# Three token tiles of values with the weight as the stationary side, and window keys cut 320 + 320, in a hybrid decoder layer

## The chip, the cores and the metric

One Trainium2 chip, 8 cores, no traffic between them: each core computes 128 of the 1,024 output rows and does for itself the work over the earlier tokens that its rows need. The metric is the device time in microseconds of the slowest core. PE is TensorE, ACT is ScalarE, DVE is VectorE, POOL is GpSimd, SP issues the transfers.

## The reference

A decoder layer with 1,024 tokens and width 1,024 in float32. What matters here is the first projection and what the attention branch takes from it:

```python
h = rms_norm(x, norm_mix_pre[i])
proj = h @ w_in[i]
(r_q, r_k, r_v, r_g, n_q, kc, vc, ks_, vs_, kw, vw, n_g, m_g) = jnp.split(proj, offsets, axis=-1)
ret = retention(...)                 # r_q, r_k, r_v: 8 heads, chunks of 128 tokens
nsa = nsa_attention(...)             # 16 query heads in 2 groups: compressed (kc, vc),
                                     # selected (ks_, vs_) and sliding-window (kw, vw) branches
mix = (g_a * ret + g_b * nsa) @ w_out[i]
x = x + rms_norm(mix, norm_mix_post[i])
# then the SwiGLU FFN (w_ffn_in, w_ffn_out) and the per-layer input gate (w_ple, w_ple_gate)
```

`vs_` (selected values) is 2 groups of 64 columns, needed for all 8 token tiles of 128 tokens. `vw` and `kw` (2 groups of 64 and of 96 columns) are needed for the last 5 tiles only, the 512-token window and the core's own tile: 640 tokens.

## The kernel before

Each product of float32 matrices is made of three products of parts (`mm3`, L306 to L308): both sides are split into a high part and the rest, and high x high, high x low and low x high are summed in a PSUM bank. Each of the three is a weight load of the stationary side (LDWEIGHTS, the PEld rows) and a matmul that streams the moving side past it.

Weights arrive through one stream (`WeightStream`): SP loads unit after unit into a ring of stages, ACT copies a unit to its high part (L287, `w_hi`), DVE makes the low part (L295, `w_lo`), and there are four pairs of such parts, so that the split of unit u waits until PE has used unit u - 4 (semaphore `used`). There is no planner: the order on each engine is the order in which the code is written out, phase by phase, and engines meet at semaphores only.

The phases are key sums, own retention, keys and values, attention, and the tail (output projection, FFN, gate). The change is in the third, `KeysAndValues`.

**Values.** Four weight units hold two 128-row slices k each; a slice has 304 columns: 128 of `vs_`, 128 of `vw`, 48 of gates. The stationary side is the token tile of `h` (transposed activations, 128 x 1,024 for each slice), the moving side the weight: 128 columns for tiles 0 to 2, which need `vs_` alone, 256 for tiles 3 to 6, 304 for tile 7. Tile t has its sums in PSUM bank t. PE passes twice over the four units, first for tiles 0 to 3 (banks 0 to 3), then, after `o_out` and `nq_out`, for tiles 4 to 7. In between and after, ACT (L860) and DVE (L912) take the results out of the banks as high and low parts, scaled by the norm of each token, which is a scalar for each partition since tokens lie on the partitions. ACT's order: values of tiles 0 to 3, splits of the first three key units, values of tiles 4 to 7, gates. DVE's order: values of tiles 0 to 3, `vector_last` (eight operations L687 of the retention branch), the three low parts of key units, values of tiles 4 to 7.

**Keys.** Four key units follow with the weight stationary and 512 tokens of `h` moving, in banks 2n and 2n + 1 for unit n. The wait on `v_low` ahead of each half says that the values have left that bank. Then come the compression products (L1018, L1024), and, on either side of L1024, the window keys of the two groups (`window_keys`): 96 weight columns stationary, 640 tokens moving as 512 and then 128, each over 8 slices. DVE takes them out (`kw`, L943), ACT makes the high part (L884, `kw_hi`), DVE the low part (L947, `kw_lo`), PE turns the queries (L1033), and SP waits for the last `kw_lo` before it loads the distance tables of the attention (L1140).

Of the kernel before, what the change touches and what calls it, by code (L numbers as in the profile page):

```python
# [22 lines left out]
P = 128  # L23
# [723 lines left out]

class KeysAndValues:
    FIRST = NT - WT
    KW_COLS = (slice(0, HALF), slice(HALF, WKEYS))  # L750
    HID_K, HID_V, MAP_K, MAP_V = 4, 5, 7, 4
    HPB = 4

    def __init__(self, K, A, ret):
        self.K, self.A, self.nc, self.ret = K, A, K.nc, ret
        sem = K.nc.alloc_semaphore
        x, z, h = AT["x"], AT["z"], AT["h"]
        K.v_sel = K.place("v_sel", [P, NT, NG, 2 * DV], F32R, z + 18)
        K.v_win = K.place("v_win", [P, WT, NG, 2 * DV], F32R, z + 26)
        K.kw_hi, K.kw_lo = K.pair("kw", [DK, NG, WKEYS + NB], z + 31)  # L760
        self.ks = K.place("ks", [DK, NG, SEQ], F32, z + 42.25)
        K.vcmp = K.place("v_cmp", [P, NG, 2 * DV], F32R, z + 54.5)
        K.gate = K.place("branch_gate", [P, 3 * NH], F32, z + 56.8125)

        self.kc = K.place("kc", [DK, NG, CMP_STRIDE, CMPC], F32, x)
        self.kw = K.place("kw", [DK, NG, WKEYS], F32, x)
        self.vc = K.place("vc", [P, NG, CMP_STRIDE // 2, CMPC], F32, x + 8.375)
        self.w1k = K.place("w1k", [DK, CMP_LEN, DK], F32, x + 12.75)
        self.w1v = K.place("w1v", [P, CMP_LEN // 2, DV], F32, x + 24.75)
        self.w2k, self.w2v = K.place("w2k", [DK, DK], F32, x + 28.75), K.place("w2v", [DV, DV], F32, x + 29.125)  # L770
        self.gk, self.gv = K.place("gelu_k", [DK, NG, NCMP], F32, x + 29.375), K.place("gelu_v", [DV, NG, NCMP], F32, x + 29.875)
        self.bias = K.place("pe_bias", [P, 2], F32, x + 30.375)
        self.pe_k, self.pe_v = K.place("pe_k", [DK, CMP_LEN], F32, x + 30.5), K.place("pe_v", [P, CMP_LEN // 2], F32, x + 30.75)
        K.ks_hi, K.ks_lo = K.pair("ks_split", [DK, NG, SEQ], h)
        K.q_hi, K.q_lo = K.pair("nq_split", [DK, NH, P], h + 16)
        self.valued, self.v_high, self.v_low = sem("valued"), sem("v_high"), sem("v_low")
        self.gated, self.masked = sem("gated"), sem("gate_masked")
        self.half0, self.keyed, self.kw_high, self.kw_low = sem("keys_half0"), sem("keys_out"), sem("kw_high"), sem("kw_low")
        self.kw_out, K.kw_low = sem("kw_out"), self.kw_low
        self.pe_copied, self.hidden = sem("pe_copied"), sem("cmp_hidden")  # L780
        self.loaded, self.zeroed = sem("cmp_loaded"), sem("cmp_zeroed")
        self.biased, self.active = sem("cmp_biased"), sem("cmp_active")
        self.mapped, self.high, self.low = sem("cmp_mapped"), sem("cmp_high"), sem("cmp_low")
        self.ks_high, self.ks_low = sem("ks_high"), sem("ks_low")
        self.q_turned, self.q_high, self.q_low = sem("nq_turned"), sem("nq_high"), sem("nq_low")
        S = K.S
        (self.v0, self.v1), (self.k0, self.k1) = (units_of(S, n) for n in ("values", "keys"))
        self.w0, self.w1 = units_of(S, "kw")
        K.kv_masked, K.kv_low, K.kv_ks_low, K.kv_q_low, K.kv_mapped, K.kv_q_turned =\
            self.masked, self.low, self.ks_low, self.q_low, self.mapped, self.q_turned  # L790

        self.copies = [2 * sum(len(p) for _, p in KEY_UNITS[:n]) for n in range(len(KEY_UNITS) + 1)]
        self.jobs = []
        for t in range(NT):
            self.jobs.append((t, K.v_sel[:, t], K.ps[:, t, 0:VS_W]))
            if t >= self.FIRST:
                self.jobs.append((t, K.v_win[:, t - self.FIRST], K.ps[:, t, VW_AT:VW_AT + VS_W]))
        self.done = [sum(1 for j in self.jobs if j[0] <= t) for t in range(NT)]
        self.hid_k = K.ps[0:DK, self.HID_K, 0:NG * CMPN].rearrange("p (g n) -> p g n", g=NG)
        self.hid_v = K.ps[0:DV, self.HID_V, 0:NG * CMPN].rearrange("p (g n) -> p g n", g=NG)  # L800
        self.out_k = K.ps[0:DK, self.MAP_K, 0:NG * NCMP]
        self.out_v = K.ps[0:NCMP, self.MAP_V, 0:NG * DV]
        self.cmp_cols = slice(WKEYS, WKEYS + NCMP)

    def kw_bank(self, g, h):
        return self.K.ps[0:DK, 2 * g + h, 0:HALF if h == 0 else WKEYS - HALF]

    def q_bank(self, b):
        return self.K.ps[0:DK, b, :]
# [42 lines left out]
    def scalar(self, act):  # L852
        nc, K, S = self.nc, self.K, self.K.S
        groups = lambda ap: ap.rearrange("p (g e) -> p g e", g=NG)

        def values(tiles):
            for t, dst, src in self.jobs:
                if t in tiles:
                    act.wait_ge(*((self.valued, t + 1) if t < PAST else (S.used, self.v1)))
                    nc.scalar.activation(dst[:, :, 0:DV], groups(src), ACT.Copy, scale=K.rstd[:, t:t + 1]).then_inc(self.v_high, 1)  # L860

        for u in range(self.v0, self.v1):
            S.split_high(act, u + 1)
        self.ret.scalar_late(act)
        values(range(HB))
        for u in range(self.v0, self.v1):
            S.split_high(act, u + S.PAIRS)
        values(range(HB, NT))
        nc.scalar.activation(K.gate[:], K.ps[:, PAST, GATE_AT:GATE_AT + 3 * NH], ACT.Sigmoid, scale=K.rstd[:, PAST:NT])\
            .then_inc(self.gated, 1)  # L870
        act.wait_ge(self.loaded, 16 * 6)
        for src, dst in self.pe_parts():
            nc.scalar.activation(dst, src, ACT.Copy).then_inc(self.pe_copied, 1)
        for u in range(self.k0, self.k1):
            S.split_high(act, u + S.PAIRS)
        for g, u in enumerate(range(self.w0, self.w1)):
            S.split_high(act, u + S.PAIRS)
            act.wait_ge(self.biased, 1 + g)
            hidden, active, rows = ((self.hid_k, self.gk, DK), (self.hid_v, self.gv, DV))[g]
            nc.scalar.activation(active[:], hidden[:, :, 0:NCMP], ACT.Gelu_apprx_tanh, bias=self.bias[0:rows, g:g + 1])\  # L880
                .then_inc(self.active, 1)
            for h in range(2):
                act.wait_ge(self.kw_out, 2 * g + h + 1)
                nc.scalar.activation(K.kw_hi[:, g, self.KW_COLS[h]], self.kw[:, g, self.KW_COLS[h]], ACT.Copy).then_inc(self.kw_high, 1)  # L884

        act.wait_ge(self.zeroed, 3)
        act.wait_ge(self.mapped, 1)
        nc.scalar.activation(K.kw_hi[:, :, self.cmp_cols], self.out_k.rearrange("p (g n) -> p g n", g=NG), ACT.Copy).then_inc(self.high, 1)
        for g in range(NG):
            for b in range(2 * g, 2 * g + 2):  # L890
                act.wait_ge(self.q_turned, b + 1)
                for j in range(self.HPB):
                    i = self.HPB * b + j
                    nc.scalar.activation(K.q_hi[:, i, :], self.q_bank(b)[:, j * P:(j + 1) * P], ACT.Copy, scale=QSCALE[i])\
                        .then_inc(self.q_high, 1)
            nc.scalar.activation(K.ks_hi[:, g, :], self.ks[:, g, :], ACT.Copy).then_inc(self.ks_high, 1)
            if g == 0:
                act.wait_ge(self.mapped, 2)
                nc.scalar.activation(K.vcmp[0:NCMP, :, 0:DV], self.out_v.rearrange("p (g n) -> p g n", g=NG), ACT.Copy)\
                    .then_inc(self.high, 1)  # L900

    def vector(self, dve):
# [13 lines left out]
        for u in range(self.v0, self.v1):  # L916
            S.split_low(dve, u + 1)
        self.ret.vector_late(dve)
        values(range(HB))
        self.ret.vector_last(dve)  # L920
        for u in range(self.v0, self.v1):
            S.split_low(dve, u + S.PAIRS)
# [42 lines left out]
    def tensor(self, pe):  # L965
        nc, K, S = self.nc, self.K, self.K.S


        def values(u, i, k, half):
            for t in range(HB * half, HB * half + HB):  # L970
                toks = slice(t * P, (t + 1) * P)
                n = VALUE_W if t == PAST else 2 * VS_W if t >= self.FIRST else VS_W
                m = mm3(nc, K.ps[:, t, 0:n], (K.h_hi[:, k, toks], K.h_lo[:, k, toks]),
# [6 lines left out]
        for u in range(self.v0, self.v1):  # L980
            pe.wait_ge(S.low_made, u + 1)
            for i, k in enumerate(S.U.cut[u][1]):
                values(u, i, k, 0)
        pe.wait_ge(K.o_out, RH)
        pe.wait_ge(K.nq_out, 3)
        for u in range(self.v0, self.v1):
            for i, k in enumerate(S.U.cut[u][1]):
                m = values(u, i, k, 1)
            m.then_inc(S.used, 1)


        def project(u, out, width, toks, k):
# [3 lines left out]
        for n, u in enumerate(range(self.k0, self.k1)):  # L996
            pe.wait_ge(S.low_made, u + 1)
            for h in range(2):
                pe.wait_ge(self.v_low, self.done[2 * n + h])
                for k in range(NK):  # L1000
                    m = project(u, K.ps[:, 2 * n + h, :], P, halves[h], k)
                m.then_inc(self.half0 if h == 0 else S.used, 1)
# [795 lines left out]
```

## Time and profile before

| | before |
|---|---|
| time of two runs | 530.64 and 525.71 us, median 528.18 |
| profiled execution | 525.71 us, its span on the slowest core 523.8 us |
| spans of the eight cores | 517.9 to 523.8 us, mean granted TensorE clock 0.988 to 0.995 |
| PE busy | 485.9 us, 93% of the span, 2,588 matmuls |
| PEld busy | 408.4 us, 78% |
| DVE, ACT, POOL busy | 361.2, 315.2, 64.8 us |
| chain that ended last | PE 67%, DVE 14%, DMA 7%, ACT 7%, issue 4% |
| moved by DMA | 90.86 MB, 173 GB/s over the span |

Busy time of PE comes from modelled ends of pipelined matmuls: neighbours overlap, so the cost of a matmul in a stream is read from the distance between two starts, not from the duration shown. The span is that of the slowest core, core 2 here; all rows shown further down are of that core and that execution.

### The profile page before, as it was taken

To read this page: it belongs to the slowest core of one execution; us is meant where nothing else is said; L and a number is where in the kernel's file an instruction comes from. 1 tells how busy PE (TensorE), PEld (TensorE's weight loads), DVE (VectorE), ACT (ScalarE), POOL (GpSimd) and SP (SyncE) were. 2 spreads that over 40 slices of the span, in tenths; PEclk is the share of its full clock that TensorE was granted. 3 is DMA by queue.
4 is the path that set the end of the run, shared out by engine and by line. 5 is a ranking of instruction groups with operands and counts; after the bars stand their busy time and mean duration, and the time that the engine had idled before them with its cause. 6 is when DMAs were issued, how large, how long until landed. Compare 5 with 4: busy or idle time off the path is not lost.

```text
span 523.8 us, 7056 instructions; the slowest of 8 cores (517.9 to 523.8 us)
## 1 busy us (share of the span) xinstructions
PE 485.9 (93%) x2588; PEld 408.4 (78%) x2588; DVE 361.2 (69%) x535; ACT 315.2 (60%) x492; POOL 64.8 (12%) x74
## 2 busy tenths in 40 slices
PE   0999999999899999999899999999887899999976
PEld 0888788898699888887678888888765678888855
DVE  2710854357754545224889999999987899999976
ACT  3671544346732410113897898788664788788874
POOL 0003000200010000000621511411401700000011
PEclk9999999999999999999999999999997999999999
DMA  7994000397892311000813334753309999999981
GB/s 203 325 319 162 1 1 1 81 299 207 268 288 112 121 40 41 0 3 12 297 41 120 122 122 137 245 197 115 122 6 300 328 331 332 320 328 333 324 288 41
DMA packets 27667, 90.86 MB, mean 173 GB/s; under 512 B 3728, under 2 KB 4368, under 8 KB 27536
## 3 DMA queue, kind: packets, MB, share of 16 engines
q1 hardware_dynamic: 27632, 90.40, 53.6%
q8 instruction: 21, 0.34, 0.3%
q14 instruction: 14, 0.11, 0.1%
HBM read 89.86 MB, written 0.52 MB: 173 GB/s over the span
## 4 chain that ended last, share of the span: by engine, by line
PE 67%; DVE 14%; DMA 7%; ACT 7%; issue 4%; POOL 1%; SPq 0%; DVEq 0%; ACTq 0%; POOLq 0%
PE ps L306 19%; PE ps L307 19%; PE ps L308 19%; DMA stage<-in_weights 7%; DVE w_lo L295 4%; PE ps L1332 3%; ACT w_hi L287 3%; DVE probs_t_lo L1269 2%; DVE probs L1256 2%; PE ps L1344 2%; PE ps L1345 2%; PE ps L1018 1%; DVE probs L1264 1%; ACT probs L1206 1%; ACT probs_t_hi L1218 1%
## 5 line engine op out<-in xcount | busy, mean ns | idle before, releaser
L295 DVE TENSOR_TENSOR w_lo<-stage,w_hi 128x1024 fp32r<-128x1024 f32 (+2 forms) x146 | 179.5, 1259 | 30.9 <-ACT w_hi L287 28.2
L287 ACT ACTIVATE w_hi<-stage 128x1024 fp32r<-128x1024 f32 (+2 forms) x146 | 149.7, 1046 | 72.1 <-PE ps L308 59.8
L306 PE MATMUL ps<-w_hi,h_hi 128*128 128x512 f32 (+3 forms) x176 | 63.6, 361 | 13.4 <-DVE w_lo L295 13.4
L307 PE MATMUL ps<-w_lo,h_hi 128*128 128x512 f32 (+3 forms) x176 | 62.7, 356 | 0.0
L308 PE MATMUL ps<-w_hi,h_lo 128*128 128x512 f32 (+3 forms) x176 | 62.6, 356 | 0.0
L306 PE MATMUL ps<-w_hi,own_t_hi 128*128 128x512 f32 x120 | 48.8, 406 | 3.7 <-DVE w_lo L295 3.1
L306 PEld LDWEIGHTS ps<-w_hi,h_hi 128*128 128x128 f32 x176 | 33.9, 193 | 18.2 <-DVE w_lo L295 14.4
L308 PE MATMUL ps<-w_hi,own_t_lo 128*128 128x512 f32 x120 | 47.3, 394 | 0.0
L307 PE MATMUL ps<-w_lo,own_t_hi 128*128 128x512 f32 x120 | 47.3, 394 | 0.0
L1218 ACT ACTIVATE probs_t_hi<-ps 128x512 fp32r<-128x512 f32 x56 | 32.4, 596 | 16.3 <-PE ps L1345 10.2
L1269 DVE TENSOR_TENSOR probs_t_lo<-ps,probs_t_hi 128x512 fp32r<-128x512 f32 x56 | 37.0, 684 | 3.4 <-ACT probs_t_hi L1218 3.1
L1332 PE MATMUL ps<-ident,probs 128*128 128x128 f32 x224 | 32.7, 274 | 5.8 <-DVE probs_t_lo L1269 4.1
L1206 ACT ACTIVATE probs<-probs,least 128x640 f32<-128x640 f32 (+2 forms) x48 | 36.9, 772 | 1.0 <-DVE least L1256 0.9
L308 PEld LDWEIGHTS ps<-w_hi,h_lo 128*128 128x128 f32 x176 | 33.7, 192 | 4.6
L307 PEld LDWEIGHTS ps<-w_lo,h_hi 128*128 128x128 f32 x176 | 33.9, 192 | 3.8
L306 PE MATMUL ps<-h_hi,w_hi 128*128 128x512 f32 (+2 forms) x96 | 35.3, 367 | 0.0
L308 PE MATMUL ps<-h_hi,w_lo 128*128 128x512 f32 (+2 forms) x96 | 35.2, 367 | 0.0
L307 PE MATMUL ps<-h_lo,w_hi 128*128 128x512 f32 (+2 forms) x96 | 35.2, 366 | 0.0
L1332 PEld LDWEIGHTS ps<-ident,probs 128*128 128x128 f32 x224 | 25.5, 140 | 9.3 <-issue 5.2
L306 PEld LDWEIGHTS ps<-w_hi,own_t_hi 128*128 128x128 f32 x120 | 22.9, 191 | 11.6 <-DVE w_lo L295 4.3
L479 DVE TENSOR_TENSOR x_split_lo<-x_rows,x_split_hi 128x512 fp32r<-128x512 f32 x14 | 9.6, 691 | 26.8 <-ACT x_split_hi L427 26.8
L308 PEld LDWEIGHTS ps<-w_hi,own_t_lo 128*128 128x128 f32 x120 | 22.8, 190 | 5.0
(219 smaller groups left out, 990.4 us busy)
## 6 DMA issues: line engine op xcount, KB each, us to landing
stage<-in_weights SPq DMA_DIRECT2D x140, 512.0 KB, 10.9
x_rows<-in_x SPq DMA_DIRECT2D x8, 512.0 KB, 14.2
x_turned<-in_x_t SPq DMA_DIRECT2D x7, 512.0 KB, 11.0
stage<-in_weights SPq DMA_DIRECT2D x4, 304.0 KB, 5.2
w1k<-in_w_k SPq DMA_DIRECT2D x1, 1152.0 KB, 9.4
stage<-in_weights SPq DMA_DIRECT2D x2, 384.0 KB, 7.5
x_turned<-in_x_t SPq DMA_DIRECT2D x2, 256.0 KB, 7.0
dmat<-in_consts SPq DMA_DIRECT2D x1, 512.0 KB, 5.4
```

Source lines behind the costliest of these rows:

```text
L287: self.nc.scalar.activation(self.hi[u % self.PAIRS][:, 0:self.U.width(u)], self.stage(u), ACT.Copy)\
L295: self.nc.vector.tensor_tensor(self.lo[u % self.PAIRS][:, 0:w], self.stage(u), self.hi[u % self.PAIRS][:, 0:w].bitcast(F32), ALU.subtract)\
L306: nc.tensor.matmul(out, a[0], b[0], start=start, stop=False)
L307: nc.tensor.matmul(out, a[0], b[1], start=False, stop=False)
L308: return nc.tensor.matmul(out, a[1], b[0], start=False, stop=stop)
L1206: m = nc.scalar.activation(e[:, hh, a:a + size], e[:, hh, a:a + size], ACT.Exp, bias=self.least[:, slot, b, hh:hh + 1], scale=-1.0, accum_ ...
L1218: nc.scalar.activation(self.t_hi[:, i % 2, :], K.ps[:, 4 + i % 2, :], ACT.Copy).then_inc(self.high, 1)
L1256: m = nc.vector.tensor_tensor_reduce(e[:, hh, a:a + size], src, d[:], SLOPE[2 * pair + hh], 3e38, ALU.add, ALU.min, self.least[:, slot, b, ...
L1269: nc.vector.tensor_tensor(self.t_lo[:, i % 2, :], K.ps[:, 4 + i % 2, :], self.t_hi[:, i % 2, :].bitcast(F32), ALU.subtract)\
L1332: m = nc.tensor.transpose(K.ps[:, 4 + i % 2, col:col + P], self.E[pair % 2][:, hh, a:a + P], K.ident[:])
L1344: nc.tensor.matmul(self.O, v, self.t_hi[:, i % 2, cols], start=(n == 0 and c == 0), stop=False)
L1345: m = nc.tensor.matmul(self.O, v, self.t_lo[:, i % 2, cols], start=False, stop=(n == NBATCH - 1 and c == 1))
```

## The change

Tiles 0 to 2 are computed with the weight's 128 `vs_` columns stationary and their 384 tokens moving, into bank 0 as values x tokens. The result is copied by ACT to a new tile in SBUF (`early`), turned back by three PE transposes into bank 1, after the second unit of the second pass, and taken out from there as before. On ACT and DVE the values of tile 3 now come ahead of those of tiles 0 to 2; the first keys wait for all three to have left bank 1. The window keys are cut at 320 of 640 tokens.

```diff
-    KW_COLS = (slice(0, HALF), slice(HALF, WKEYS))
+    KW_COLS = (slice(0, WKEYS // 2), slice(WKEYS // 2, WKEYS))
...
+    EARLY_BANK, TURNED_BANK = 0, 1
...
+        self.early = K.place("v_early", [P, self.FIRST * P], F32, z + 44.5)
...
-        for t in range(NT):
-            self.jobs.append((t, K.v_sel[:, t], K.ps[:, t, 0:VS_W]))
+        for t in [*range(self.FIRST, HB), *range(self.FIRST), *range(HB, NT)]:
+            src = K.ps[:, t, 0:VS_W] if t >= self.FIRST else K.ps[:, self.TURNED_BANK, t * P:(t + 1) * P]
+            self.jobs.append((t, K.v_sel[:, t], src))
...
-        self.done = [sum(1 for j in self.jobs if j[0] <= t) for t in range(NT)]
+        self.done = {j[0]: n + 1 for n, j in enumerate(self.jobs)}
+        self.done.update((t, self.done[self.FIRST - 1]) for t in range(self.FIRST))
...
-        return self.K.ps[0:DK, 2 * g + h, 0:HALF if h == 0 else WKEYS - HALF]
+        return self.K.ps[0:DK, 2 * g + h, 0:WKEYS // 2]
... (ACT)
-                    act.wait_ge(*((self.valued, t + 1) if t < PAST else (S.used, self.v1)))
+                    if t < self.FIRST:
+                        act.wait_ge(self.early_turned, 1)
+                    elif t < PAST:
+                        act.wait_ge(self.valued, t - self.FIRST + 1)
+                    else:
+                        act.wait_ge(S.used, self.v1)
...
-        values(range(HB))
+        act.wait_ge(self.early_valued, 1)
+        nc.scalar.activation(self.early[:], K.ps[:, self.EARLY_BANK, 0:self.FIRST * P], ACT.Copy).then_inc(self.early_out, 1)
+        values(range(self.FIRST, HB))
+        values(range(self.FIRST))
... (DVE)
-        values(range(HB))
+        values(range(self.FIRST, HB))
+        values(range(self.FIRST))
... (PE)
+        early = slice(0, self.FIRST * P)
+
+        def early_values(u, i, k):
+            return mm3(nc, K.ps[:, self.EARLY_BANK, early], S.pair(u, slice(i * VALUE_W, i * VALUE_W + VS_W)),
+                       (K.h_hi[:, k, early], K.h_lo[:, k, early]), k == 0, k == NK - 1)
...
-                values(u, i, k, 0)
+                m = early_values(u, i, k)
+                if k == NK - 1:
+                    m.then_inc(self.early_valued, 1)
+                values(u, i, k, range(self.FIRST, HB))
...
-                m = values(u, i, k, 1)
+                m = values(u, i, k, range(HB, NT))
             m.then_inc(S.used, 1)
+            if u == self.v0 + 1:
+                pe.wait_ge(self.early_out, 1)
+                for t in range(self.FIRST):
+                    toks = slice(t * P, (t + 1) * P)
+                    m = nc.tensor.transpose(K.ps[:, self.TURNED_BANK, toks], self.early[:, toks], K.ident[:])
+                m.then_inc(self.early_turned, 1)
...
-                pe.wait_ge(self.v_low, self.done[2 * n + h])
+                pe.wait_ge(self.v_low, self.done[max(2 * n + h, self.FIRST - 1)])
```

## Rows read from the trace of the kernel before

**Rows 1.** Stretches: us, busy (instructions) of PE, PEld, DVE, ACT, POOL, clock, DMA, GB/s
```profile
150.00:176.00 26.00, 26.00 (x212) 25.60 (x211) 11.66 (x38) 10.40 (x25) 2.60 (x7) 1.00 0.54 185
176.00:217.00 41.00, 41.00 (x182) 33.95 (x182) 18.78 (x25) 4.60 (x10) 0.00 (x0) 1.00 0.12 39
217.00:246.00 29.00, 28.32 (x210) 24.30 (x209) 7.65 (x15) 6.47 (x15) 0.00 (x0) 1.00 0.01 2
...
420.00:505.00 85.00, 83.52 (x378) 68.27 (x376) 77.13 (x75) 69.90 (x77) 1.30 (x2) 1.00 0.99 328
```

**Rows 2.** PE in order of time, first pass, one slice: start, us, operation
```profile
157.60 0.23 PE L306 MATMUL ps<-w_hi,h_hi 128*128 128x128 f32 x1
157.66 0.27 PE L307 MATMUL ps<-w_lo,h_hi 128*128 128x128 f32 x1
...
158.55 0.33 PE L306 MATMUL ps<-w_hi,h_hi 128*128 128x256 f32 x1
158.72 0.28 PE L307 MATMUL ps<-w_lo,h_hi 128*128 128x256 f32 x1
...
158.96 0.22 PE L306 MATMUL ps<-w_hi,h_hi 128*128 128x128 f32 x1
```

**Rows 3.** PE, second pass, tile 7 and the matmul after it
```profile
162.75 0.30 PE L306 MATMUL ps<-w_hi,h_hi 128*128 128x304 f32 x1
...
163.17 0.28 PE L306 MATMUL ps<-w_hi,h_hi 128*128 128x256 f32 x1
```

**Rows 4.** PE, first key unit, the weight stationary, 512 tokens moving
```profile
174.25 0.39 PE L306 MATMUL ps<-h_hi,w_hi 128*128 128x512 f32 x1
...
174.93 0.39 PE L306 MATMUL ps<-h_hi,w_hi 128*128 128x512 f32 x1
```

**Rows 5.** PE, window keys, group 0: second and last wide, fourth and last narrow
```profile
224.58 0.39 PE L307 MATMUL ps<-h_lo,w_hi 128*96 128x512 f32 x1
...
229.69 0.40 PE L308 MATMUL ps<-h_hi,w_lo 128*96 128x512 f32 x1
...
230.15 0.25 PE L306 MATMUL ps<-h_hi,w_hi 128*96 128x128 f32 x1
...
231.85 0.25 PE L308 MATMUL ps<-h_hi,w_lo 128*96 128x128 f32 x1
```

**Rows 6.** The chain that ended last: four transposes of the attention
```profile
301.22 0.44 PE ps L1332 x4
```

**Rows 7.** ACT in order of time: values of tiles 0 to 3, splits of key units
```profile
160.80 1.45 ACT L860 ACTIVATE v_sel<-ps,rstd 128x128 fp32r<-128x128 f32 x4 [7.62 <-PE ps L308]
...
164.91 1.06 ACT L287 ACTIVATE w_hi<-stage 128x1024 fp32r<-128x1024 f32 x1 [2.41 <-PE ps L308]
...
170.85 1.06 ACT L287 ACTIVATE w_hi<-stage 128x1024 fp32r<-128x1024 f32 x1 [1.91 <-PE ps L308]
```

**Rows 8.** DVE in order of time: vector_last and the first key unit
```profile
163.06 2.13 DVE L687 TENSOR_SCALAR ret_o<-ret_o,gn_mv,gn_rstd 128x128 f32<-128x128 f32 x8
166.01 1.23 DVE L295 TENSOR_TENSOR w_lo<-stage,w_hi 128x1024 fp32r<-128x1024 f32 x1 [0.81 <-ACT w_hi L287]
```

**Rows 9.** The chain, 243 to 251 us, behind the last window keys
```profile
243.66 0.70 DVE kw L943
...
245.05 0.90 DVE kw_lo L947 x2
...
246.39 3.34 DMA d_cmp<-in_consts
```

**Rows 10.** Tile kw: durations ns min/median/max, starts, forms
```profile
L943 DVE TENSOR_TENSOR kw<-ps,rstd_row x4: 275/481/686, 232.1 to 244.3; 96x512 f32<-96x512 f32 x2, 96x128 f32<-96x128 f32 x2
```

**Rows 11.** Stretches as in Rows 1, at the norm behind the output projection
```profile
398.00:400.00 2.00, 0.00 (x0) 0.00 (x0) 1.15 (x3) 0.67 (x1) 1.34 (x2) 0.84 0.86 289
400.00:406.00 6.00, 5.22 (x15) 3.74 (x16) 4.50 (x9) 0.80 (x3) 0.00 (x0) 0.50 0.98 295
```

**Rows 12.** Stretches as in Rows 1, between the attention and the tail
```profile
380.00:393.00 13.00, 10.91 (x58) 8.71 (x57) 10.72 (x18) 8.51 (x13) 0.00 (x0) 1.00 0.03 10
```

More of the change, by code:

```diff
@@ L775, in __init__ @@
         K.q_hi, K.q_lo = K.pair("nq_split", [DK, NH, P], h + 16)
+        self.early = K.place("v_early", [P, self.FIRST * P], F32, z + 44.5)
+        self.early_valued, self.early_out, self.early_turned = sem("early_valued"), sem("early_out"), sem("early_turned")
         self.valued, self.v_high, self.v_low = sem("valued"), sem("v_high"), sem("v_low")
@@ L966, in tensor, with values @@
         nc, K, S = self.nc, self.K, self.K.S
-        def values(u, i, k, half):
-            for t in range(HB * half, HB * half + HB):
+        early = slice(0, self.FIRST * P)
+        def early_values(u, i, k):
+            return mm3(nc, K.ps[:, self.EARLY_BANK, early], S.pair(u, slice(i * VALUE_W, i * VALUE_W + VS_W)),
+                       (K.h_hi[:, k, early], K.h_lo[:, k, early]), k == 0, k == NK - 1)
+        def values(u, i, k, tiles):
+            for t in tiles:
                 toks = slice(t * P, (t + 1) * P)
```

## The prediction

> **What bounds the kernel now.** I first read the page: TensorE is busy for 93% of the span and makes 67% of the chain of waits. That is an average over stages, so I cut the span into stretches. From 150 to 246 us, the stage that the change touches, PE has no gap but one of 0.7 us at its very end (28.32 of 29 us busy), while the low part of the last window keys is made [rows 1]. The weight loads are busy for 25.6 of 26 us during the values, and for 34 of 41 during the keys [rows 1]. What PE saves here is saved in this stage, unless the saving uncovers something. DVE and ACT are under half busy here [rows 1].
>
> Then I read the stage matmul by matmul, by the distance from start to start. One slice of the first pass takes 158.96 - 157.60 = 1.36 us: nine matmuls of 128 columns (tiles 0 to 2, three each) in 0.95 us and three of 256 (tile 3) in 0.41 us [rows 2]. The narrow ones follow each other at (158.55 - 157.66)/8 = 0.111 us. With 256 columns the distance is (158.96 - 158.72)/2 = 0.12 us, behind one long step of 0.17 at the change of shape; so twice the columns cost almost nothing more. With 304 columns it is 0.42/3 = 0.140 [rows 3], with 512 and the weight stationary 0.68/3 = 0.227 [rows 4]. Below some 256 columns the loads set the pace, above it the columns do. With only 96 stationary columns the narrow ones come at (231.85 - 230.15)/20 = 0.085 and the wide ones at (229.69 - 224.58)/22 = 0.232 [rows 5], which fits: a smaller load, the same streaming.
>
> **The change, part by part.**
>
> First pass. Per slice, nine matmuls at 128 columns become three at 384. No row has 384. From 304 to 512 columns the distance grows by 0.087 over 208, so 384 gives 0.140 + 80 x 0.087/208 = 0.173. The close bounds are 0.170 (three quarters of 0.227) and 0.177 (0.140 x 384/304); the far ones, by the nearest rows on either side, are 0.140 and 0.227. Tile 3 now follows a wide matmul and loses its long step: 3 x 0.12 = 0.36. A slice is 0.519 + 0.36 = 0.88 instead of 1.36, so 0.48 is saved, times 8 slices **3.9 us** (3.85). Far bounds: 3 x 0.140 gives 4.6, 3 x 0.227 gives 2.6.
>
> Transposes. Three, at 0.44/4 = 0.11 [rows 6]: **0.33 us** on PE, in the middle of the second pass. The wait ahead of them is for ACT's copy out of bank 0, asked for at the end of the first pass and needed 5.9 us later (two units of the second pass, each (170.85 - 164.91)/2 = 2.97 [rows 7]). ACT sat idle for 7.62 us before its first value copy [rows 7], so the copy, about 0.6 us, is hidden. Queued behind that wait on PE are the last two units. If ACT's cover were gone, PE would pay the copy, 0.6. Bounds 0 to 0.6, I take 0.33.
>
> ACT and DVE behind them. This is the new chain, and it needs a clock. The keys began at 174.25 - 0.69 = 173.56, one triple ahead of the row shown [rows 4], so the second pass began four units earlier, at 161.68. With 3.85 saved it begins at 157.8, its second unit ends at 163.75, the transposes with their drain at about 164.3. ACT's in-order queue holds the splits of key units 1 to 3 behind the three value copies. Four such copies took 1.45 [rows 7], three about 1.0: 164.3 to 165.2. Split of key unit 1 (1.06 [rows 7]): to 166.25. It was at 164.91 to 165.97, so it is hardly later on the clock, but PE is now 3.5 us ahead. DVE: its three low parts of values end at about 166.1, then `vector_last`, 2.13 us [rows 8], to 168.2, then the low part of key unit 1, 1.23 us [rows 8], to 169.5. PE comes to the keys at 157.8 + 11.9 + 0.33 = 170.0. So it waits for nothing, by **0.5 us**. That is thin: before, the low part was ready at 167.24 and PE came at 173.56. Later key units are far from it, since PE spends 48 x 0.227 = 10.9 us in each. The key weights themselves have landed: at 164.91 the split waited for PE, not for DMA [rows 7]. The stages come free some 2 us later on the clock than before; the DMA queue is next to idle from 176 to 246 us [rows 1], so I cost that at nothing.
>
> Window keys. Per group and slice a triple at 512 and one at 128 become two triples at 320. From 304 columns, 0.140 + 16 x 0.087/208 = 0.147, and the 96-column rows lie 0.002 to 0.005 above the others at 512, so 0.149. Before: 0.232 + 0.085 = 0.317 a pair; after 0.298. Times 24 pairs and 2 groups: **0.9 us**. Bounds: 320/512 of 0.232 is 0.145, gain 1.3; a straight line from 0.085 at 128 to 0.232 at 512 gives 0.1585, gain 0.
>
> Behind the last window keys stands the chain `kw`, `kw_hi`, `kw_lo` twice, from 243.66 to 245.95 [rows 9]. The halves become equal: DVE takes 0.275 us for 128 and 0.686 for 512 [rows 10], so 0.48 for 320, ACT about as much, and the chain is 4 x 0.48 = 1.9 with the handovers 2.0, against 2.29. The table transfers start by as much earlier [rows 9], but the ACT queue, full here with the query splits, gains only about 0.1. I take **0.2 us**, between 0 and 0.3.
>
> The sum is 3.9 - 0.33 + 0.9 + 0.2 = **4.65 us**.
>
> Does it reach the end? The tail streams weights with DMA at 0.99 [rows 1], so a gain inside the tail would be worth little. Ours lies ahead of it: between attention and tail DMA is at 0.03 [rows 12], so the stream begins when the program frees its stages and moves forward with the rest. I take all of it.
>
> The Trainium skill, "TensorE: Matmul & The Clock Gate", section "Back-to-back issue gap", gives a sustained spacing of about 81 ns at 128 columns and 131 ns at 512. By an estimate from that page, 384 columns would take 114 ns and 320 columns 106 ns; the first pass would save only 8 x (9 x 81 - 3 x 114) ns = 3.1 us and the window keys nothing, as 131 + 81 = 2 x 106. The trace does not agree at either end, 0.111 and 0.227 us here [rows 2, 4], and the measurement decides.
>
> **The rivals.**
>
> *Straight line.* The cost grows evenly with the columns, with no flat part under 256. Then 384 costs 0.111 + 256 x 0.116/384 = 0.188, a slice saves 1.36 - 0.564 - 0.36 = 0.44, 3.5 in all; the window keys save nothing. 3.5 - 0.33 + 0.1 = 3.3 us. Against it stands the 256-column distance of 0.12, where the line would have 0.150. 522.4 us. The rule of the Trainium skill told above would have it nearly so. The chance is 0.08.
>
> *Keys late, a little.* The 0.5 us margin is worked out over six steps on two engines. If the chain runs 1 to 3 us longer and the clock holds, 0.5 to 2.5 go off the gain: 521.6 to 523.6. Chance 0.09.
>
> *Lost in the tail.* The tail is paced by memory, and DMA makes 7% of the chain of waits. If the stream's end did not move with its start, nothing would be gained: 525.7. Against it is the pause ahead of it [rows 12]. Chance 0.08.
>
> *Slower: a stall that drops the clock.* Place: PE ahead of the first key unit, waiting for its low part. At the norm PE does nothing from 398 to 400 us, and the clock is at 0.50, the 1.2 GHz level, from 400 to 406 [rows 11]; 6 us at half speed lose 3 us of work. A stall in front of the keys that drops the clock likewise costs its own length and 3 us: it decides from a stall of 1.65 us on with the fall, of 4.65 without. Were the key chain 3.5 us later than my clock has it, PE would stall 3.0: 3.0 + 3.0 - 4.65 = 1.35 slower, 527.1 us. For it: `early_turned` stands in front of ACT's whole queue. Against: every step of that chain has its row. Chance 0.04.
>
> **How the numbers follow.** The forecast has a chance of 0.71. The sum stands against the profiled execution, 525.71: 521.1, a span of 519.2. The median of the two runs lies 2.5 higher, at 528.18, and would give 523.5. I put the number at 522.0, nearer to the execution whose rows I used. Low end: the far bounds (4.6 and 1.3 instead of 3.9 and 0.9) give 5.8 us, 519.9, less 1.4 for runs that differ: 518.5. High end: the no-gain case, 525.7, plus 1.8 for the same: 527.5. Over 2%, about what a measurement of this kernel can tell from no change, is 10.5 us. No case reaches it either way; what I leave is for what I did not see: faster 0.03, within 0.94, slower 0.03.
>
> **What would show it.** First pass: 24 matmuls of 128x384 at a distance of 0.17, the pass over in some 7.0 us instead of 10.9. Three transposes with PE not waiting. No wait of PE for `w_lo` ahead of the first key unit. Window keys at 0.15 for 320 tokens, 7.2 us a group. The start of the attention 4.6 us earlier and the same distance at the end. Wrong would be a PE wait at the first key unit, a 384-column distance over 0.18, or a gain at 246 us that is gone at the end.

## The result, and the profile after

| | before | changed |
|---|---|---|
| median | 527.42 us (10 runs, 525.5 to 530.64) | 523.08 us (11 runs, 521.32 to 524.69) |
| ratio to before, 95% interval | | 0.9915, 0.9892 to 0.9938 |
| profiled execution | 525.71, span 523.8 | 521.73, span 519.9 |
| spans of the cores | 517.9 to 523.8 | 513.3 to 519.9 |

The change gives 0.85% with an interval of 0.6 to 1.1%, or 4.5 us of 527.4 (3.3 to 5.7). A difference under 2% is called no change here; the interval itself leaves out 1, so the kernel is faster by less than that. 522.0 was forecast within 518.5 to 527.5, and a gain of 4.65 us. In some executions of every kernel the cores of one die show a lower clock and the time is some per cent longer; they are left out of all ratios and of the medians given with them. In two later comparisons the changed kernel had 0.9905 (0.9873 to 0.9938) and 0.9916 (0.9894 to 0.9938).

The page of the changed kernel, the head, the busy times and the clock:

```profile
span 519.9 us, 6967 instructions; the slowest of 8 cores (513.3 to 519.9 us)
...
PE 484.2 (93%) x2543; PEld 409.5 (79%) x2543; DVE 360.0 (69%) x535; ACT 314.5 (60%) x493; POOL 65.0 (12%) x74
...
PEclk9999999999999999999899999999997999999989
```

PE has 45 matmuls fewer, 48 gone and 3 transposes come, and is busy for less than 2 us less. That row can't show a gain of 4 us, because it counts overlapping durations. Of the clock the page has three dips where before had one: near 400 us as before, near 250 us, which is looked into below, and a small one near 500 us, which is not.

The starts of the matmuls show it. PE in order of time, core 2, the first matmul of the first pass, its last slice, and the first matmul of the second pass (start, us, operation):

```profile
149.95 0.42 PE L306 MATMUL ps<-h_hi,w_hi 128*128 128x384 f32 x1
...
156.21 0.34 PE L306 MATMUL ps<-h_hi,w_hi 128*128 128x384 f32 x1
156.38 0.34 PE L307 MATMUL ps<-h_lo,w_hi 128*128 128x384 f32 x1
156.56 0.34 PE L308 MATMUL ps<-h_hi,w_lo 128*128 128x384 f32 x1
156.74 0.28 PE L306 MATMUL ps<-w_hi,h_hi 128*128 128x256 f32 x1
...
157.09 0.28 PE L306 MATMUL ps<-w_hi,h_hi 128*128 128x256 f32 x1
```

A slice is 157.09 - 156.21 = 0.88 us, where [rows 2] have 1.36. The 384-column distance is (156.74 - 156.21)/3 = 0.177, and the long step at the change of shape is gone. The whole pass, from its first matmul to the first of the second pass, takes 157.09 - 149.95 = 7.14 us. Before it took 161.68 - 150.71 = 10.97:

```profile
150.71 0.30 PE L306 MATMUL ps<-w_hi,h_hi 128*128 128x128 f32 x1
...
161.68 0.28 PE L306 MATMUL ps<-w_hi,h_hi 128*128 128x256 f32 x1
```

The transposes of the changed kernel and the start of its keys:

```profile
163.03 0.49 PE L1017 MATMUL ps<-ident,v_early 128*128 128x128 f32 x3
163.27 0.36 PE L306 MATMUL ps<-w_hi,h_hi 128*128 128x256 f32 x1
...
169.16 0.30 PE L308 MATMUL ps<-w_hi,h_lo 128*128 128x304 f32 x1
169.30 0.39 PE L306 MATMUL ps<-h_hi,w_hi 128*128 128x512 f32 x1
```

From 163.03 to the keys at 169.30 it is 6.27 us for two units of 2.97 and three transposes, which leaves 0.33 for them. PE goes from the values into the keys at the usual distance, 0.14 us: it waits for nothing. What the keys would wait for, DVE and ACT of the same core:

```profile
163.56 0.88 ACT L870 ACTIVATE v_sel<-ps,rstd 128x128 fp32r<-128x128 f32 x3 [5.62 <-PE ps L1017]
164.32 2.02 ACT L287 ACTIVATE w_hi<-stage 128x1024 fp32r<-128x1024 f32 x2
```

```profile
164.47 0.87 DVE L925 SCALAR_TENSOR_TENSOR v_sel<-ps,rstd,v_sel 128x128 fp32r<-128x128 f32 x3 [5.89 <-ACT v_sel L870]
165.25 2.14 DVE L687 TENSOR_SCALAR ret_o<-ret_o,gn_mv,gn_rstd 128x128 f32<-128x128 f32 x8
167.30 3.50 DVE L295 TENSOR_TENSOR w_lo<-stage,w_hi 128x1024 fp32r<-128x1024 f32 x3
```

The first of the three low parts is ready at 167.30 + 1.23 = 168.5, and PE comes at 169.3: a margin of 0.8 us.

Window keys, second and last of one group:

```profile
220.25 0.31 PE L307 MATMUL ps<-h_lo,w_hi 128*96 128x320 f32 x1
...
226.94 0.31 PE L308 MATMUL ps<-h_hi,w_lo 128*96 128x320 f32 x1
```

That is 6.69 us over 46 steps, 0.1455 us each, against 0.232 and 0.085 in [rows 5].

**A ruler for the stage.** The cores reach this stage at different times (146.5 to 151.0 us before), so a stretch is better than a clock time: from ACT's first copy of the retention output (L642) to DVE's first attention scores. The tiles' rows of core 0 have both starts ("x to y" behind the durations). Before:

```profile
L642 ACT ACTIVATE ret_o<-ps,consts x8: 361/382/412, 150.5 to 152.2; 128x128 f32<-128x128 f32 x8
L1256 DVE CUSTOM_DVE_ANT_0 probs<-ps,d_win x16: 808/822/825, 249.5 to 360.3; 128x640 f32<-128x640 f32 x16
```

Changed:

```profile
L642 ACT ACTIVATE ret_o<-ps,consts x8: 362/385/415, 148.7 to 150.4; 128x128 f32<-128x128 f32 x8
L1285 DVE CUSTOM_DVE_ANT_0 probs<-ps,d_win x16: 809/822/827, 242.9 to 353.7; 128x640 f32<-128x640 f32 x16
```

249.5 - 150.5 = 99.0 us before, 242.9 - 148.7 = 94.2 after: 4.8 us. Six of eight cores have 99.0 before and six have 94.2 after. The exceptions are 99.3 and 99.6 before, 95.2 and 95.7 after; they are looked into below. The others are called the quiet cores. All experiments are read with this ruler first, since it is good to 0.1 us where whole times spread by 3 and more. It ends at the first scores, so it does not show what becomes of a gain later.

### The profile page after: what moved, and what is told of

It reads as the page before. It is cut to its first block, busy times and chain, and to the rows that moved or that the text cites. A ratio compares the mean times of both kernels' runs of the same rounds, so it can differ in the third digit from the quotient of the medians.

```text
span 519.9 us, 6967 instructions; the slowest of 8 cores (513.3 to 519.9 us)
## 1 busy us (share of the span) xinstructions
PE 484.2 (93%) x2543; PEld 409.5 (79%) x2543; DVE 360.0 (69%) x535; ACT 314.5 (60%) x493; POOL 65.0 (12%) x74
## 4 chain that ended last, share of the span: by engine, by line
PE 70%; DVE 13%; ACT 6%; DMA 5%; issue 3%; POOL 1%; SPq 0%; DVEq 0%; ACTq 0%; POOLq 0%
PE ps L306 20%; PE ps L307 20%; PE ps L308 20%; DVE w_lo L295 4%; DMA stage<-in_weights 4%; PE ps L1361 3%; DVE probs_t_lo L1298 2%; DVE probs L1285 2%; PE ps L1373 2%; ACT w_hi L287 2%; PE ps L1374 2%; PE ps L1047 1%; DVE probs L1293 1%; DMA x_turned<-in_x_t 1%; ACT probs L1235 1%
## 5 line engine op out<-in xcount | busy, mean ns | idle before, releaser
L306 PE MATMUL ps<-w_hi,h_hi 128*128 128x512 f32 (+2 forms) x152 | 56.9, 375 | 12.7 <-DVE w_lo L295 12.7
L307 PE MATMUL ps<-w_lo,h_hi 128*128 128x512 f32 (+2 forms) x152 | 56.1, 369 | 0.0
L308 PE MATMUL ps<-w_hi,h_lo 128*128 128x512 f32 (+2 forms) x152 | 55.9, 368 | 0.0
L306 PEld LDWEIGHTS ps<-w_hi,h_hi 128*128 128x128 f32 x152 | 29.2, 192 | 17.4 <-DVE w_lo L295 13.6
L306 PE MATMUL ps<-h_hi,w_hi 128*128 128x512 f32 (+2 forms) x104 | 37.6, 361 | 0.0
L307 PE MATMUL ps<-h_lo,w_hi 128*128 128x512 f32 (+2 forms) x104 | 37.5, 360 | 0.0
L308 PE MATMUL ps<-h_hi,w_lo 128*128 128x512 f32 (+2 forms) x104 | 37.5, 360 | 0.0
L308 PEld LDWEIGHTS ps<-w_hi,h_lo 128*128 128x128 f32 x152 | 29.1, 192 | 4.7
L307 PEld LDWEIGHTS ps<-w_lo,h_hi 128*128 128x128 f32 x152 | 29.2, 192 | 3.8
```

What stands on the lines that cost most here:

```text
L306: nc.tensor.matmul(out, a[0], b[0], start=start, stop=False)
L307: nc.tensor.matmul(out, a[0], b[1], start=False, stop=False)
L308: return nc.tensor.matmul(out, a[1], b[0], start=False, stop=stop)
```

## The experiments

| kernel | stretch on quiet cores | whole time, ratio to before |
|---|---|---|
| before | 99.0 | |
| changed | 94.2 | 0.9915, 0.9905, 0.9916 |
| window keys only | 97.7 | 0.9983 (0.9957 to 1.0009) |
| values only | 95.5 | 0.9918 (0.9900 to 0.9936) |
| turned, but narrow | 98.0 | 527.29 us in one execution, before 527.64 |
| window keys 384 + 256 | 94.2 to 94.3 | 523.26, before 527.64 |
| transposes one unit later | 96.6 | 525.73, before 527.64 |
| transposes behind the last unit | 101.1 to 102.5 | 531.87, before 527.64 |
| tables early | 94.2 on all cores | 0.9897 and 0.9893 |

**The two parts by themselves.** First the window keys alone, in the kernel before:

```diff
-    KW_COLS = (slice(0, HALF), slice(HALF, WKEYS))
+    KW_COLS = (slice(0, WKEYS // 2), slice(WKEYS // 2, WKEYS))
...
-        return self.K.ps[0:DK, 2 * g + h, 0:HALF if h == 0 else WKEYS - HALF]
+        return self.K.ps[0:DK, 2 * g + h, 0:WKEYS // 2]
```

> The kernel before with nothing but the window keys cut 320 + 320. Measure: the stretch from ACT's first retention copy (L642) to DVE's first attention scores on the quiet cores, 99.0 us before and 94.2 us after. Theory (the gain is the sum of PE distances): 48 pairs lose 0.317 - 0.292 = 0.025 us each = 1.2 us, and the equal halves shorten the copy chain by 0.1 to 0.3: stretch 97.6, whole kernel 1.3 to 1.5 us under before. Rival (straight line in the columns): stretch 98.8 to 99.0, no gain.

Stretch 97.7 us on four cores and 97.8 on one, the other three 98.2 to 98.8: a gain of 1.3. The straight line is out. In the whole time the ratio is 0.9983, 0.9 us, with an interval from 2.3 faster to 0.5 slower: alone, this part can't be told from nothing there. This part also tells the width from the count: before and after, a group has 48 matmuls with 48 weight loads and streams the same 640 tokens. Only the cut differs, and the stage is 1.3 us shorter, so the gain does not need fewer instructions.

Then the values alone, which is the changed kernel with those two edits taken back.

> The changed kernel with the window keys cut 512 + 128 as before: only the values part of the change. Theory: 8 slices x 0.48 = 3.85, less 0.33 for three transposes = 3.5 us: stretch 95.5 us (99.0 before), whole kernel about 3.5 us under before, and the two parts add up to the whole change. Rival (parts interact, for example since PE waits somewhere only with both): the two gains do not add up to 4.8 us of stretch.

Stretch 95.5 to 95.6 on seven cores, 97.2 on one. Its executions gave no ratio, so the kernel was timed again.

> The values part alone once more, as its timing was disturbed. Stretch 95.5 us again, 3.5 us under before in the whole, ratio 0.9935 give or take 0.002; the rival (only both parts together gain) would have 0.997 or more.

The stretch was 95.5 to 95.6 on five cores and 96.6 to 96.9 on the other three, the ratio 0.9918, 4.3 us; expected was 3.5, which lies within the interval (3.4 to 5.3). 3.5 and 1.3 make the 4.8 of the whole change: in the stage the parts add up to 0.1 us. The whole time cannot confirm it: beside this run the full change had 0.9916, no better than the values alone with 0.9918. That the part of the window keys reaches the end is therefore not shown by any whole time.

> The changed kernel once more, as the partner of the next run on one chip. So far the ratio to before was 0.9915 and 0.9905; 0.989 to 0.993 expected.

> The changed kernel again, beside the others on the same chip. Stretch 94.2 us on the quiet cores, ratio to before 0.989 to 0.994.

The stretch is 94.1 to 94.3 on six cores of the one and four of the other.

**Width, or which side is stationary.** The weight stays stationary and the result is copied and turned as in the changed kernel, but each tile is streamed by itself into its own bank:

```diff
-            return mm3(nc, K.ps[:, self.EARLY_BANK, early], S.pair(u, slice(i * VALUE_W, i * VALUE_W + VS_W)),
-                       (K.h_hi[:, k, early], K.h_lo[:, k, early]), k == 0, k == NK - 1)
+            for t in range(self.FIRST):
+                toks = slice(t * P, (t + 1) * P)
+                m = mm3(nc, K.ps[:, t, 0:P], S.pair(u, slice(i * VALUE_W, i * VALUE_W + VS_W)),
+                        (K.h_hi[:, k, toks], K.h_lo[:, k, toks]), k == 0, k == NK - 1)
+            return m
```

The copy to `early` reads the three banks.

> The changed kernel with the weight stationary as there, but each of the three tiles streamed by itself, 128 tokens a matmul, into banks 0 to 2: nine narrow matmuls a slice again, with copy and transposes as changed. It separates the width of the moving side from which side is stationary. Theory (width alone gives the gain, the load of 128 columns at 0.111 us is the floor): the 3.85 us come back, stretch 98.0 us. Rival (which side is stationary matters): stretch under 97.

98.0 us on four cores, 98.1 on one, as the theory had it; the other three have 98.4 to 99.8. It is also what the parts make of the 99.0 before: less 1.3 for the window keys, plus 0.33 for the transposes. PE of core 0, one slice:

```profile
153.27 0.22 PE L306 MATMUL ps<-h_hi,w_hi 128*128 128x128 f32 x1
153.33 0.28 PE L307 MATMUL ps<-h_lo,w_hi 128*128 128x128 f32 x1
...
154.22 0.33 PE L306 MATMUL ps<-w_hi,h_hi 128*128 128x256 f32 x1
154.40 0.28 PE L307 MATMUL ps<-w_lo,h_hi 128*128 128x256 f32 x1
```

(154.22 - 153.33)/8 = 0.111 us and the long step of 0.18 behind them, just as in [rows 2], with the sides exchanged. The gain is in the width alone, and a kernel that only turns pays for the transposes and gets nothing.

**Another cut of the window keys.**

```diff
-    KW_COLS = (slice(0, WKEYS // 2), slice(WKEYS // 2, WKEYS))
+    KW_COLS = (slice(0, 3 * P), slice(3 * P, WKEYS))
```

> The changed kernel with the window keys cut 384 + 256 instead of 320 + 320. Theory (above the floor the distance is a constant of about 0.013 us plus the columns, so every cut above the floor costs the same): 0.173 + 0.119 = 0.292 us a pair, the stretch at 94.2 to 94.4 with the copy chain 0.1 longer. Rival (equal halves are special): stretch 94.8 or more.

94.2 to 94.3 on five cores, 94.5 to 95.5 on the other three. (The slice of the bank is cut to match.) PE of core 0, first group, the last 18 matmuls of the wide part and the 24 of the other:

```profile
218.97 0.34 PE L306 MATMUL ps<-h_hi,w_hi 128*96 128x384 f32 x1
...
221.94 0.34 PE L308 MATMUL ps<-h_hi,w_lo 128*96 128x384 f32 x1
222.11 0.28 PE L306 MATMUL ps<-h_hi,w_hi 128*96 128x256 f32 x1
...
224.82 0.28 PE L308 MATMUL ps<-h_hi,w_lo 128*96 128x256 f32 x1
```

That is 2.97/17 = 0.175 us at 384 columns and 2.71/23 = 0.118 at 256, 0.293 a pair, where two of 320 have 0.291. So it is not the equal halves; it is that neither part is narrow.

**What the keys wait for next.** In the changed kernel `if u == self.v0 + 1` places the transposes. One unit later, `self.v0 + 2`:

> The changed kernel with the three transposes one unit later in the second pass (2.97 us). In the changed kernel the low part of the first key unit is ready at 168.5 us and PE comes at 169.3, a margin of 0.8 us. Theory (the chain transposes, value copies, retention steps, split is what the keys wait for next): PE waits 2.97 - 0.8 = 2.2 us for w_lo ahead of the first key unit, stretch 96.4 us; the clock stays at 1.00. Rival (the margin is not what I read, the split does not hang on the transposes): no wait, stretch 94.2. Second rival: the stall drops the clock and costs 1 to 3 us more.

The waits of PE from 160 to 235 us (total, times, longest) and stretches of core 0:

```profile
PE ps L306 <- DVE w_lo L295: 2.1, 1, 2.1
```

```profile
170.00:174.00 4.00, 4.00 (x18) 3.29 (x19) 4.00 (x10) 3.73 (x10) 0.00 (x0) 1.00 0.68 178
174.00:178.00 4.00, 4.00 (x19) 3.34 (x18) 3.58 (x6) 0.00 (x0) 0.00 (x0) 1.00 0.80 224
```

and of core 1, with the same wait of 2.1:

```profile
170.00:174.00 4.00, 1.91 (x15) 1.66 (x15) 4.00 (x13) 4.00 (x10) 0.00 (x0) 1.00 0.00 0
174.00:178.00 4.00, 4.00 (x11) 3.17 (x12) 4.00 (x10) 3.60 (x10) 0.00 (x0) 0.57 0.75 188
```

All eight cores have this wait of 2.1 us, where 2.97 - 0.8 = 2.2 was expected, so the chain and its margin are as read. The stretch is 96.6 on four cores. On cores 1 and 4 the same wait was followed by a fall of the clock, on core 1 to a mean of 0.57 over the 4 us shown, and the stretch is 98.3: the fall costs 1.7 us more. The two cores left, 96.9 and 97.2, have the clock at 1.00 and a late table (below). Both the theory and the second rival came true, on different cores of one run.

Then two units later, behind the last one, `self.v0 + 3`:

> The changed kernel with the three transposes behind the last unit of the second pass, two units (5.94 us) later. Theory of the slower rival of the prediction: PE stalls 5.94 - 0.8 = 5.1 us, the clock falls to 0.50 and costs up to 3 us more: stretch 99.3 without and up to 102.3 with the fall, so no better than before or worse. Rival: no fall of the clock, 99.3. Other rival: no wait, 94.2.

Waits of PE and stretches, core 6:

```profile
PE ps L306 <- DVE w_lo L295: 5.1, 1, 5.1
```

```profile
171.00:173.00 2.00, 0.00 (x0) 0.00 (x0) 2.00 (x9) 2.00 (x4) 0.00 (x0) 1.00 0.00 0
173.00:179.00 6.00, 4.88 (x12) 3.82 (x13) 6.00 (x13) 4.88 (x15) 0.00 (x0) 0.50 0.56 112
```

PE stands for 5.1 us, then works at 0.50, the 1.2 GHz level, for about 6 us; all eight cores have the same wait, and on all of them the clock falls, during it or behind it. The stretch is 101.1 to 102.5 on the eight cores: 94.2 and 5.1 make 99.3, so the fall costs 1.8 to 3.2 us. All of them are above the 99.0 of before, and the one whole time is 4.2 us slower. So the slower rival of the prediction is a real mechanism. The change stays clear of any wait by where the transposes are, with 0.8 us to spare. One unit later, with a wait of 2.1 us, all eight stretches were still under the 99.0 of before.

**Where the two late cores come from.** In the changed kernel core 2 reached its scores after 95.7 us instead of 94.2. DVE of core 2, the end of the stage:

```profile
242.86 1.67 DVE L971 SCALAR_TENSOR_TENSOR nq_split_lo<-ps,nq_split_hi 96x128 fp32r<-96x128 f32 x8 [0.37 <-ACT nq_split_hi L907]
245.92 0.82 DVE L1285 CUSTOM_DVE_ANT_0 probs<-ps,d_win 128x640 f32<-128x640 f32 x1 [1.40 <-issue]
```

and core 0:

```profile
241.31 1.67 DVE L971 SCALAR_TENSOR_TENSOR nq_split_lo<-ps,nq_split_hi 96x128 fp32r<-96x128 f32 x8 [0.38 <-ACT nq_split_hi L907]
242.89 0.81 DVE L1285 CUSTOM_DVE_ANT_0 probs<-ps,d_win 128x640 f32<-128x640 f32 x1
```

The DMA issues of core 2 (KB, us to landing), and then of core 0:

```profile
d_win<-in_consts SPq DMA_DIRECT2D x1, 320.0 KB, 4.8
d_cmp<-in_consts SPq DMA_DIRECT2D x1, 32.0 KB, 5.2
```

```profile
d_win<-in_consts SPq DMA_DIRECT2D x1, 320.0 KB, 2.7
d_cmp<-in_consts SPq DMA_DIRECT2D x1, 32.0 KB, 2.7
```

One table took 5.2 us to land on core 2 and 2.7 on core 0. "Issue" is time for which the profile shows no releaser; of the two things that DVE waits for there, the scores had been out for over 2 us (their last matmul started at 243.25), so it was the tables: `d_cmp` was issued at 240.59 and landed 5.2 us later, at 245.8, and DVE began at 245.92. The other late core, core 5, fits too: its table took 4.8 us, DVE waited 1.0, and its stretch is 95.2. Behind the late scores PE waited for DVE, and its clock fell. The wait of PE, 240 to 250 us, and the stretch behind it, core 2:

```profile
PE ps L306 <- DVE least L1285: 2.1, 1, 2.1
```

```profile
248.00:252.00 4.00, 4.00 (x13) 3.18 (x13) 2.23 (x8) 2.39 (x7) 1.04 (x2) 0.57 0.99 320
```

The remedy that this points to: the tables wait for the last `kw_lo` since they lie on `kw`. Put `kw` on weights of the compression, which are used up by then, and load the tables once the first compression product is done:

```diff
-        self.kw = K.place("kw", [DK, NG, WKEYS], F32, x)
+        self.kw = K.place("kw", [DK, NG, WKEYS], F32, x + 19.5)
...
-        sp.wait_ge(K.kv_mapped, 2)
-        sp.wait_ge(K.kw_low, 2 * NG)
+        sp.wait_ge(K.kv_hidden, 1)
```

(`kv_hidden` is the semaphore `hidden` that the last matmul of L1047 raises.)

> The changed kernel with the scratch of the window keys placed elsewhere, so that the distance tables of the attention are loaded some 20 us earlier, once the compression product is done, instead of behind the last low part of the window keys. On core 2 of the changed kernel DVE waited 1.40 us for such a table, PE stood for 2.12 us and the clock fell to 0.5 until 252 us; on quiet cores DVE waited for nothing. Theory (a late table is one of the things that make the slowest core slow): quiet cores stay at 94.2, no core is above 94.4 and none has a clock under 0.97 near 250 us; the time falls by 0.5 to 1.5 us against the changed kernel. Rival (the slowest core is made at the end of the weight stream): the stretch evens out but the time stays within 0.3 us of the changed kernel.

Tile `d_win`, core 5:

```profile
L1285 DVE CUSTOM_DVE_ANT_0 probs<-ps,d_win x16: 805/821/826, 242.1 to 352.9; 128x640 f32<-128x640 f32 x16
L1169 SPq DMA_DIRECT2D d_win<-in_consts x1: 328/328/328, 218.0 to 218.0; - x1
```

The load goes out at 218.0 and is needed at 242.1. The stretch is 94.2 on all eight cores, and no core has a clock under 1.00 between 240 and 254 us. 0.9897 (0.9867 to 0.9927) stands beside 0.9905 of the changed kernel in the same comparison, and the medians were 520.0 and 520.7. It was timed once more:

> The kernel with the early tables once more, beside the changed kernel. Its time was 0.9897 of before where the changed kernel had 0.9905, too near to tell. The trace showed the stretch at 94.2 us on all eight cores, against up to 95.6 on three of eight. Theory (the late cores set the time in part): 0.3 to 1.5 us under the changed kernel. Rival (the end of the weight stream picks the slowest core): within 0.3 us of it.

Again 94.2 on eight of eight, and 0.9893 (0.9868 to 0.9918) beside 0.9916, medians 520.9 and 521.8. Over three profiles of the changed kernel eight cores of 24 were above 94.4; over two of this one none of 16. So the lateness is removed, and both comparisons lean to 0.4 and 1.2 us less by the ratios, but the intervals overlap: that the whole time is better is likely and not shown, and the rival, a time within 0.3 us of the changed kernel, is not excluded. Which core is the slowest is also decided elsewhere. From the first scores to the end the cores of this kernel need 272.2 to 274.4 us in one profile and 272.1 to 276.3 in the other; in the changed kernel's first profile it is 272.1 to 276.0. What makes that spread was not tested.

## Why the prediction was right, and where its sizes were off

*First pass, 3.85 us.* On core 2 it takes 7.14 us against 10.97 before: 3.83. The 384-column distance was taken as 0.173 and is 0.177, at the upper close bound. That costs 24 x 0.004 = 0.1 us, and the rest of the slice, 0.35 and not 0.36, gives 8 x 0.01 = 0.08 back: the size of the sum is so close in part by luck.

*Transposes, 0.33.* 0.33 in the rows. The wait ahead of them was covered: ACT's copy took 0.49 us from 156.93 and was needed at 163.0. First pass and transposes together were put at 3.5 and the values-only kernel has 3.5.

*Keys wait for nothing, margin 0.5.* No wait; the margin is 0.8. The two queues hand over more tightly than I summed, each time by 0.1 us or less (ACT's value copies 0.88 and not 1.0, `vector_last` to the low part 2.05 and not 2.13). The experiment with one unit more measured it from the other side, a wait of 2.1, so 2.97 - 2.1 = 0.9.

*Window keys, 0.9.* This term was under-sized: 48 x (0.317 - 0.291) = 1.25 us. I had added 0.002 for the 96-column rows to 0.147, and the distance is 0.1455. An error of 0.007 us in a pair counts 48 times.

*The chain behind them, 0.2.* On core 0 the last matmul of the window keys starts at 242.86 before and 236.31 changed, and DVE's first scores at 249.53 and 242.89: 6.67 and 6.58 us, so the chain gave 0.1. The copies themselves got shorter by more, from 243.15 to 245.42 before and from 236.66 to 238.57 after, 2.27 against 1.91 us, and PE's wait of 0.68 us for `kw_lo` is gone. The scores did not follow, as they come behind the query splits of ACT and DVE; of the two sizes in the prediction, 0.29 for the tables and 0.1 for ACT's queue, the second counts on a quiet core. Over-sized by 0.1, this term takes back part of the 0.35 that the window keys were short: 4.8 us in the stage where 4.65 stood.

*The gain reaches the end.* 4.8 us in the stage and 4.5 (3.3 to 5.7) in the whole. The tail did not swallow it, so the rival "lost in the tail" is out. From the first scores to the end the median core needs 272.8 us before and 274.3, 272.4 and 272.7 in the three profiles of the changed kernel, so the distance is the same in two of three; why the first has 1.5 us more was not looked into. What I had not weighed is that the slowest core was a late one in the profile before and in all three of the changed kernel, though in the two profiles at the head of this document only by 0.2 and 0.1 us over a quiet core. A table that lands late is a chance event in both kernels: before, DVE waited 0.5 and 0.2 us on the two late cores.

*The slower rival's price.* I put the fall of the clock at 3 us and so the turning point at a stall of 1.65 us. With a stall of 2.1 us six cores kept the clock and two lost 1.7 us by it, so that the stage was still faster than before; at 5.1 us it was 1.8 to 3.2. The mechanism was right, and its price, taken from one row, lies near the upper end of what these two runs show.

*The number 522.0.* It stands 1.1 us under the measured 523.08, and most of that is the base: 522.0 and 4.65 make 526.65, where the median of before came out at 527.42. The gain between the medians is 4.34.

*The Trainium skill's spacing*, "TensorE: Matmul & The Clock Gate", section "Back-to-back issue gap", came to 0.114 and 0.106 us for 384 and 320 columns by my estimate. The runs show 0.177 and 0.1455. What fits the floor that decides this case is the same page's section "LDWEIGHTS (loading the stationary operand)", by which a load takes its columns over 1.2 in ns. By an estimate from it that is 107 ns for 128 columns and 80 for 96; the rows have distances of 0.111 and 0.085 us [rows 2, 5].

## What to carry to other kernels

Read a stream of matmuls by the distance between starts and look for the form where the distance no longer falls with the width. Work below that width is paid at a price that goes with the stationary columns, here 0.111 us for 128 and 0.085 for 96, and joining it, or cutting it so that no part is narrow, is worth the difference times the count. Which side is stationary made no difference here. When a step is turned, place the turning so early that the queues behind it keep their lead, and know the lead in microseconds: here it is 0.8, and turning one unit later takes 2.97. Measure such a change by a stretch between two events of one core, as that shows tenths where the whole time shows only microseconds.

## What the runs showed of the hardware

With 128 stationary columns the distance between matmuls was 0.111 us at 128 moving columns, 0.117 at 256, 0.140 at 304, 0.177 at 384 and 0.227 at 512; with 96 it was 0.085 at 128, 0.118 at 256, 0.1455 at 320, 0.175 at 384 and 0.232 at 512. With both operands 128 wide, exchanging them left it at 0.111. The same wait of 2.1 us on PE was followed by half the clock on two cores of eight and by none on the others, and the fall itself cost 1.7 us (stretch 98.3 against 96.6). With a wait of 5.1 us the clock fell on every core, on the one shown for about 6 us. The landing time of a 32 KB table spread from 2.7 to 5.2 us between two cores of one execution, and with it whether DVE waits for it: not at all, or 1.4 us.
